# Two transformer blocks in one kernel: the first expansion by Strassen's scheme too, and the modulation rows in other stages

### What does this kernel compute?

```python
def depthwise_conv(x, w, b):          # 3 taps along the tokens, per channel
    ...
    return y + b

def conv_glu(h, w_up, conv_w, conv_b, w_down):        # first block
    gate, val = jnp.split(h @ w_up, 2, axis=-1)       # 1024 -> 2 x 2816
    gate = depthwise_conv(gate, conv_w, conv_b)
    return (jax.nn.silu(gate) * val) @ w_down

def swiglu(h, w_in, w_out):                           # second block
    a, b = jnp.split(h @ w_in, 2, axis=-1)
    return (jax.nn.silu(a) * b) @ w_out

# second block
mod = (c_act @ ada_w[i] + ada_b[i])[:, None, :]       # 1024 -> 6 x 1024
sh1, sc1, g1, sh2, sc2, g2 = jnp.split(mod, 6, axis=-1)
h = rmsnorm(x, mix_norm_pre[i]) * (1.0 + sc1) + sh1   # ahead of the attention
...
h = rmsnorm(x, ffn_norm_pre[i]) * (1.0 + sc2) + sh2   # ahead of swiglu
```

### Which lines change?

The first expansion's last 20 blocks go by the same seven products as the second's. A class holds what differs between the two stages: first block, semaphore counts, buffers. In the first expansion ScalarE's centre tap reads the gate sum and writes another buffer, VectorE's two outer taps follow, then SiLU, and GpSimd makes the gated product. In both expansions one low part more goes from VectorE to GpSimd, the fourth sum lies in SBUF instead of a PSUM bank, and the third sum shares its bank with the copied quarter. The contraction's first two blocks are rounded by quarters in place of whole, as the last Strassen block's slots come free; VectorE makes the low parts of one of them and GpSimd those of the other. The 24 modulation rows are taken thus: six during the output projection of the first block, six within the first expansion (one in each third turn), four in the contraction, and eight in the second block's projection to keys, values and queries.

```diff
-SEVEN0, SEVENS = B_UP2 + 2, 20
+SEVENS, FIRSTS = 20, (B_UP + 2, B_UP2 + 2)
+QUARTERED = tuple(b + SEVENS + k for b in FIRSTS for k in range(2))
...
+        sum1, sum2, sum3, a21, sum4 = ps[0][:, :], ps[1][:, :], ps[7][:, :], ps[7][:, :], ysq_buf[:, :]
         product_at = [ps[bank][:, col:col + 256] for bank, col in ((4, 0), (5, 256), (5, 0), (6, 0), (4, 256), (6, 256), (5, 0))]
-        p1_copy, p5_copy, u3, u4 = ([ada[:, 2048 * u + 256 * k:2048 * u + 256 * k + 256] for u in range(2)] for k in range(4))
-        gate_sum, value_sum = ([ada[:, 2048 * u + 512 * k:2048 * u + 512 * k + 512] for u in range(2)] for k in (2, 3))
-        USED0, HIGH0, LOW0 = used_after(SEVEN0 - 1), high_after(SEVEN0 - 1), low_after(SEVEN0 - 1)
-
-        def raw_quarter(n, q):
-
-            return w_raw[(SEVEN0 + n) % 2][:, 512 * q:512 * q + 512]
-
-        def slot_source(n, p):
-
-            return (raw_quarter(n, 0), sum2, raw_quarter(n, 1), sum3, sum1, sum4, raw_quarter(n, 3))[p]
+        BY_POOL, BY_DVE = {0: 1, 2: 2, 5: 3, 6: 4}, {1: 1, 3: 2, 4: 3}
...
+        up1 = Stage(B_UP + 2, 32, 0, True, 6144, 24576, A(24576, 4096))
+        up2 = Stage(B_UP2 + 2, 88, 1, False, 11264, 7168, ada[:, :])
...
+        ROW_AT = (*range(12), *range(20, 24), *range(12, 20))
+        ROW_TURN = {q: 2 + 3 * (q - 6) for q in range(6, 12)}
...
+            def weighed(st, n, i=0):
+
+                pool.wait_ge(tap_silu, 17 + 22 * st.order + n + 2 * i)
+                pool.wait_ge(seven_more, 40 * st.order + 2 * n + 2 + 4 * i)
+                pool.wait_ge(seven_sum, 80 * st.order + 4 * n + 4 + 8 * i)
+                nc.gpsimd.tensor_tensor(HID[:, bass.ds(n + 2 + 2 * i, 1), :].rearrange("p a n -> p (a n)"), st.conv_out[n % 2], st.value[n % 2],
+                                        ALU.mult).then_inc(tile_free, 2)
+
+            def pool_turn(st, n, i=0, weigh=True):
+                low_slot(st, n + 1, 0, i)
+                low_slot(st, n + 1, 2, i)
+                if st.conv and weigh:
+                    weighed(st, n - 1, i)
+                more_sums(st, n, i)
+                low_slot(st, n + 1, 5, i)
+                low_slot(st, n + 1, 6, i)
+
+            def pool_sevens(st):
+                low_slot(st, 0, 0)
+                low_turned(st, 2)
+                low_turned(st, 0)
+                low_slot(st, 0, 2)
+                low_turned(st, 3)
+                low_slot(st, 0, 5)
+                low_slot(st, 0, 6)
+                pool_turn(st, 0, weigh=False)
+                pool_turn(st, 1)
+                with pool.Fori(0, 8) as i:
+                    pool_turn(st, 2, i)
+                    pool_turn(st, 3, i)
...
+                more_sums(st, 19)
+                b = st.first + SEVENS + 1
+                for q in range(4):
+                    if q == 3 and st.conv:
+                        weighed(st, 19)
+                    pool.wait_ge(hi_done, high_after(b - 1) + q + 1)
+                    if q == 3:
+                        pool.wait_ge(lo_done, low_after(b - 1))
+                    part = slice(512 * q, 512 * q + 512)
+                    last = nc.gpsimd.tensor_tensor(w_lo[b % 2][:, part], w_raw[b % 2][:, part], w_hi[b % 2][:, part], ALU.subtract)
+                last.then_inc(lo_done, 1)
...
-            lows(B_UP + 2, 28)
+            pool_sevens(up1)
+            lows(B_DOWN + 2, 6)
...
+            def seven(st, n, i=0):
+
+                for p in range(7):
+                    if p in BY_POOL:
+                        pe.wait_ge(lo_done, st.low + 4 * n + BY_POOL[p] + 8 * i)
+                    else:
+                        pe.wait_ge(seven_low, st.dve + 1 + 3 * n + BY_DVE[p] + 6 * i)
+                    if n == 0 and p in (3, 4, 6):
+                        pe.wait_ge(t_low, 3 * st.order + {3: 1, 4: 2, 6: 3}[p])
+                    if n and p == 0:
+                        pe.wait_ge(seven_snap, 40 * st.order + 2 * n + 4 * i)
+                    if n and p == 1:
+                        pe.wait_ge(seven_sum, 80 * st.order + 4 * n + 8 * i)
+                    if p == 4:
+                        pe.wait_ge(seven_snap, 40 * st.order + 2 * n + 1 + 4 * i)
+                    if p in (5, 6):
+                        pe.wait_ge(seven_sum, 80 * st.order + 4 * n + (2 if p == 5 else 1) + 8 * i)
+                    hi, lo = (st.part[part][p].rearrange("p (k n) -> p k n", k=4) for part in range(2))
+                    x_hi, x_lo = operand[p]
+                    for k in range(4):
+                        for m, (w, x) in enumerate(((hi, x_hi), (hi, x_lo), (lo, x_hi))):
+                            last = nc.tensor.matmul(product_at[p], w[:, k], x[:, k], start=k == 0 and m == 0, stop=k == 3 and m == 2)
                     last.then_inc(half_used, 1)
...
-            tiles(B_UP + 2, F_UP + 4, 9)
-            last_turn(B_UP + 20, F_UP + 40)
+            sevens(up1)
...
+            def center_tap(st, n, i=0):
+                act.wait_ge(seven_sum, 80 * st.order + 4 * n + 3 + 8 * i)
+                act.wait_ge(seven_more, 40 * st.order + 2 * n + 2 + 4 * i)
+                j = bass.ds(n + 2 + 2 * i, 1)
+                nc.scalar.activation(st.conv_out[n % 2], st.gate[n % 2], ACT.Identity, bias=fconv[:, 3, j], scale=fconv[:, 1, j]).then_inc(tap_done, 1)
+
+            def gate_silu(st, n, i=0):
+                if st.conv:
+                    act.wait_ge(seven_taps, n + 1 + 2 * i)
+                else:
+                    act.wait_ge(seven_sum, 80 * st.order + 4 * n + 3 + 8 * i)
+                buf = (st.conv_out if st.conv else st.gate)[n % 2]
+                nc.scalar.activation(buf, buf, ACT.Silu).then_inc(tap_silu, 1)
+
+            def act_turn(st, n, i=0, copy=True, silu=True):
+                for p in range(7):
+                    if p == 0:
+                        snapshot(st, n, p, st.p1_copy, i)
+                    if p == 4:
+                        snapshot(st, n, p, st.p5_copy, i)
+                    if p == 6:
+                        if copy:
+                            copy_a21(st, n + 2, i)
+                        if st.conv:
+                            center_tap(st, n, i)
+                        else:
+                            gate_silu(st, n, i)
+                    high_slot(st, n + 1, p, i)
+                    if p == 2 and st.conv and silu:
+                        gate_silu(st, n - 1, i)
...
+            def quarter_high(b, q, used):
+                sem_in, loaded = raw_in[b % 2], 16 * (b // 2 + 1)
+                act.wait_ge(sem_in, loaded)
+                act.wait_ge(half_used, used)
+                part = slice(512 * q, 512 * q + 512)
+                nc.scalar.activation(w_hi[b % 2][:, part], w_raw[b % 2][:, part], ACT.Copy).then_inc(hi_done, 1)
+
+            def last_act_turn(st):
+                b = st.first + SEVENS
+                for p in range(7):
+                    used = st.used + 7 * 19 + p + 1
+                    if p == 0:
+                        snapshot(st, 19, p, st.p1_copy)
+                    if p == 4:
+                        snapshot(st, 19, p, st.p5_copy)
+                    if p == 6:
+                        if st.conv:
+                            center_tap(st, 19)
+                        else:
+                            gate_silu(st, 19)
...
+            def outer(st, n):
+                dve.wait_ge(tap_done, 16 + 22 * st.order + n + 1)
+                outer_taps(st.conv_out[n % 2], st.gate[n % 2], fconv, slice(n + 2, n + 3), S, seven_taps)
+
+            def gated_sums(st, n, i=0):
+
+                dve.wait_ge(tap_silu, 17 + 22 + n + 2 * i)
+                dve.wait_ge(seven_more, 40 * st.order + 2 * n + 2 + 4 * i)
+                dve.wait_ge(seven_sum, 80 * st.order + 4 * n + 4 + 8 * i)
+                nc.vector.tensor_tensor(HID[:, bass.ds(n + 2 + 2 * i, 1), :].rearrange("p a n -> p (a n)"), st.gate[n % 2], st.value[n % 2],
+                                        ALU.mult).then_inc(tile_free, 2)
+
+            def finish(st, n, i=0):
+                if st.conv:
+                    outer(st, n)
+                else:
+                    gated_sums(st, n, i)
+
+            def dve_turn(st, n, i=0):
+                if n:
+                    left_value(st, n - 1, i)
+                first_sums(st, n + 1, i)
+                last_sums(st, n + 1, i)
+                if n:
+                    finish(st, n - 1, i)
+                left_gate(st, n, i)
+                low_slot(st, n + 1, 1, i)
+                third_sum(st, n, i)
+                low_slot(st, n + 1, 3, i)
+                low_slot(st, n + 1, 4, i)
+                right_gate(st, n, i)
...
+                left_value(st, 18)
+                finish(st, 18)
+                left_gate(st, 19)
+                b = st.first + SEVENS
+
+                def quarter_low(q):
+                    dve.wait_ge(hi_done, high_after(b - 1) + q + 1)
+                    part = slice(512 * q, 512 * q + 512)
```

(193 more changed lines are left out.)

394 lines of the change are left out of this document (167 added, 227 removed).

### What does the profiler show before the change?

How to read it: one execution, slowest core, us unless ns; L and a number is a source line. 1 busy time by engine, 2 the same in 40 slices (tenths; PEclk the granted TensorE clock), 3 DMA queues, 4 the chain that set the end, 5 groups by cost and what they waited for, 6 DMA issues and landing times.

```text
span 1334.8 us, 20078 instructions
## 1 busy us (share of the span) xinstructions
PE 1279.5 (96%) x7184; PEld 1061.4 (80%) x7184; DVE 706.2 (53%) x1326; ACT 625.3 (47%) x1113; POOL 604.3 (45%) x516
## 2 busy tenths in 40 slices
PE   8999999999999999999999999999989999998998
PEld 1688888676787888888888778766868999996886
DVE  2576652668436444443532371686368888871113
ACT  3712445686335323322323464687375656552232
POOL 0334243268243544444655824354515555545561
PEclk9999999899898999999999989899999999999999
DMA  9417548041142555555323412110302232332221
GB/s 391 184 67 257 207 149 175 0 149 43 64 165 105 203 189 189 193 194 202 139 93 110 156 64 87 40 49 33 126 1 96 94 123 96 104 116 95 94 95 63
DMA packets 27405, 166.80 MB, mean 125 GB/s; under 512 B 2976, under 2 KB 5280, under 8 KB 8656
## 3 DMA queue, kind: packets, MB, share of 16 engines
q1 hardware_dynamic: 25328, 151.31, 32.6%
q10 hardware_dynamic: 2016, 14.68, 3.0%
HBM read 163.85 MB, written 6.32 MB: 127 GB/s over the span
## 4 chain that ended last, share of the span: by engine, by line
PE 83%; DVE 7%; ACT 4%; DMA 3%; issue 2%; POOL 1%; SPq 0%; ACTq 0%; DVEq 0%; POOLq 0%
PE bank L297 38%; PE bank L1749 14%; PE bank L356 12%; PE bank L333 6%; DMA ada_ring<-ada_dram 2%; DVE ada_ring L2196 1%; PE bank L1441 1%; PE bank L1413 1%; PE bank L569 1%; PE bank L583 1%; PE bank L760 1%; PE bank L555 1%; DVE arena L2261 1%; DMA w_raw<-w_dram 1%; PE bank L736 1%
## 5 line engine op out<-in xcount | busy, mean ns | idle before, releaser
L290 POOL TENSOR_TENSOR w_lo<-w_raw,w_hi 128x512 fp32r<-128x512 f32 x248 | 343.7, 1417 | 463.8 <-ACT w_hi L281 463.8
L297 PE MATMUL bank<-h_hi,w_hi 128*128 128x512 f32 x768 | 305.0, 397 | 7.0 <-DVE h_lo L472 4.3
L297 PE MATMUL bank<-h_lo,w_hi 128*128 128x512 f32 x768 | 302.5, 394 | 0.0
L297 PE MATMUL bank<-h_hi,w_lo 128*128 128x512 f32 x768 | 302.2, 394 | 0.0
L281 ACT ACTIVATE w_hi<-w_raw 128x2048 fp32r<-128x2048 f32 x65 | 124.5, 1915 | 216.4 <-PE bank L297 91.0
L297 PEld LDWEIGHTS bank<-h_hi,w_hi 128*128 128x128 f32 x768 | 146.3, 190 | 38.3 <-issue 7.1
L297 PEld LDWEIGHTS bank<-h_hi,w_lo 128*128 128x128 f32 x768 | 146.3, 190 | 31.0
L297 PEld LDWEIGHTS bank<-h_lo,w_hi 128*128 128x128 f32 x768 | 146.3, 190 | 29.2
L1371 POOL TENSOR_TENSOR w_lo<-w_raw,w_hi 128x512 fp32r<-128x512 f32 x60 | 79.0, 1317 | 102.8 <-ACT w_hi L2107 102.8
L1749 PE MATMUL bank<-arena_rounded,w_hi 128*128 128x256 f32 x640 | 113.3, 278 | 0.2 <-DVE w_lo L2549 0.2
L2389 DVE TENSOR_TENSOR h_lo<-arena,h_hi 128x1024 fp32r<-128x1024 f32 x22 | 31.8, 1455 | 137.1 <-ACT h_hi L1943 129.8
(11 more groups left out here) (315 smaller groups left out, 2545.9 us busy)
## 6 DMA issues: line engine op xcount, KB each, us to landing
w_raw<-w_dram SPq DMA_DIRECT2D x92, 1024.0 KB, 4.8
ada_ring<-ada_dram SPq DMA_DIRECT2D x30, 1024.0 KB, 4.8
ada_ring<-ada_dram ACTq DMA_DIRECT2D x14, 1024.0 KB, 4.9
arena<-ada_dram SPq DMA_DIRECT2D x4, 1024.0 KB, 9.5
arena<-x_dram SPq DMA_DIRECT2D x2, 2048.0 KB, 11.6
bias_copies<-bias_rows SPq DMA_DIRECT2D x1, 4096.0 KB, 17.7
arena<-bias_copies SPq DMA_DIRECT2D x4, 768.0 KB, 5.7
ada_ring<-rpb_dram SPq DMA_DIRECT2D x16, 128.0 KB, 9.2
```

The source lines that it names most:

```text
L290: last = nc.gpsimd.tensor_tensor(w_lo[b % 2][:, part], w_raw[b % 2][:, part], w_hi[b % 2][:, part], ALU.subtract)
L297: last = nc.tensor.matmul(bank[:, :], w[:, ft, k, :], x[:, k, :], start=k == first and m == 0, stop=k == final and m == 2)
```

### How long did it take before?

| | |
|---|---|
| median of three runs | 1332.73 us (1330.62 to 1333.67) |
| profiled execution, its own time | 1336.58 us |
| span of the trace | 1334.8 us |
| TensorE (PE) busy | 1279.5 us, 96% |
| VectorE (DVE) busy | 706.2 us, 53% |
| ScalarE (ACT) busy | 625.3 us, 47% |
| GpSimd (POOL) busy | 604.3 us, 45% |
| low part of 128 x 512 by VectorE in the second expansion | 0.688 us |
| granted TensorE clock, mean | 0.98 |

### Faster or slower?

The kernel now needs 3.3% more time.

The kernel became slower: 1377.5 us (1375.8 to 1378.9) against 1333.2 (four executions each), a ratio of 1.0329 with a 95% interval of 1.0311 to 1.0347. The profiled execution has a span of 1374.4 us, 39.6 more than before. Busy time over the span: TensorE 1268.8 us (92%), VectorE 844.1 (61%), ScalarE 694.4 (51%), GpSimd 704.8 (51%); mean granted TensorE clock 0.965. TensorE has less to do than before (1279.5 us) and waits more.

A forecast was written before the change was run, and what follows sets the result against it. The prediction took TensorE to set the pace in both expansions, with VectorE the tight one. Its terms, -21.6 - 4 + 3 + 1.5 + 4 = -17, gave 1316 us, range 1306 to 1328.

The forecast's parts named there:

- The moved rows ride in other stages on a VectorE that is idle half the time there: 0.: Modulation rows moved to other stages: VectorE is idle half the time there, so they cost 0.
- The six turns with a row need some 10.4 us and may slip: +4.: First expansion, VectorE: a row is two instructions of 1.2 us; +4 us for turns with a row and longer taps.
- The durations of VectorE's pieces: First expansion, VectorE: 1.2 us for each of a row's two instructions, 0.75 a tap; 7.8 of 9.7 us a block.
- Twenty blocks at 9.7 us in place of 10.8: -21.6.: First expansion, TensorE: twenty blocks go from plain form to Strassen's scheme, 1.08 us less each, 21.6 us off the path.
- Its tail: First expansion's end: taps, SiLU and product come after the last matmul, +1.5 us.
- The start: First expansion's start: it now also gets the scheme's stall, 2.8 us in the second expansion, +3 us.
- The second expansion's end: Wait of 5.1 us for GpSimd's low part: by quarters, half on VectorE, some 4 us of it goes.
- The strongest way to the other side: First expansion: taps take 1.25 us, VectorE needs 10.9 us a block, about 1335 us; slower at all had chance 0.06.
- GpSimd held too: First expansion: GpSimd goes from 5.4 to 8.0 us a block with one more low part and the product, and holds.

### Why was the prediction wrong?

The prediction was 1316 us, 17 less than before; the kernel took 1377.5, 44.3 more. The cause is the new places of the second modulation's rows, in VectorE's program and in the queue of transfers, and not Strassen's scheme. With the 20 moved rows and their loads left out and all else as changed, the kernel took 1314.6 us; the rows cost 62.9 us, and what is left of the change gains 17.8.

- "The moved rows ride in other stages on a VectorE that is idle half the time there: 0." This step failed, with a true premise: VectorE was idle. Leaving out the six rows in the output projection gave 20.4 us back, and leaving out the eight in the second block's projection gave 17.9. The idle time was time in which it waited for the next tile, and what it does with each tile holds the next step of another engine. In the output projection VectorE came to the first row before its transfer had landed and stood for 7.0 us, and for 8.4 us at the fifth; meanwhile finished tiles lay in PSUM, ScalarE waited up to 14 us for VectorE's residual sum before it could square it and round the next weights, GpSimd waited for the rounded weights, and TensorE stood still for 13.5 us. With transfers and waits kept and only the dot products of these six rows left out, the kernel took 1369.0 us, 8.5 less; without the six rows at all it took 1357.1. So dot products and transfers share the 20.4 us, some 9 to 12 each. The wait at the fifth row was in part of the kernel's own making: its transfer is issued behind the load of a weight block, and that load needs a buffer that GpSimd freed only at 394.0 us, with the low part that had been held up as told; the row landed at 401.4. In the second block's projection VectorE's copy that frees two PSUM banks for the attention's first score products stood behind the last row, and TensorE waited 16.3 us for it. Of the time before that copy VectorE stood 14.5 us at three rows' transfers (2.8, 5.9 and 5.9), each again issued behind a weight block's load; no run took these waits apart from the dot products there.

  An instruction of VectorE did not pass one that waited: while the row's transfer was on its way, the sums for tiles already done stood behind it. The Trainium skill says in "PSUM — Partial Sum Buffer", section "Engine vs sequencer instructions", that the queues of ScalarE, VectorE and GpSimd are strictly first in, first out; the trace agrees, with these 7.0 and 8.4 us.

- "The six turns with a row need some 10.4 us and may slip: +4." The step asked about VectorE's throughput, and the size was off by a factor of six: with those six rows left out the kernel took 1352.8 us, 24.7 less. What counted was the length of one piece of work at that place. The row stood between two sums; the second of them frees a bank that TensorE needs 2.8 us after the first can start. The row took 4.6 us there (508.7 to 513.3), and TensorE stood 2.6 us, six times, 15.6 in all. Behind five of the six stalls the granted clock fell to 0.50 for some 3 us; over 20 us it was about 0.91 in place of 1.00, and a product took 128 ns in place of 115.6: about 136 x 12.4 ns = 1.7 us more for each. The sum, 15.6 + 5 x 1.7 = 24.1 us, is what the expansion lost (239.3 us against 215.2 without these rows). With the same rows cut in two halves, each at the end of its own turn, the kernel took 1358.6 us and 18.9 us came back, though VectorE was busier in the same stretches (18.0 of 20 us against 16.6 on average).

- The durations of VectorE's pieces were taken from a stage with less work on GpSimd: 2 x 1.2 us for a row, 0.75 for a tap. In the new stage the mean dot product took 1.76 us (1.22 and 2.31 within one row), the first tap 1.13, and an addition of two elements 1.09 where it had been 0.16. All of these read SBUF alone; a sum with one input in PSUM kept its 0.69. The slow ones start while a subtraction on GpSimd runs. The second tap, which reads SBUF alone too, started in a gap of GpSimd's and kept 0.75. A row's first dot product was already running when the subtraction began: it kept its 1.22, and the subtraction took 2.04 us in place of 1.30. In the kernel before, the rows of the first expansion read from 445 to 500 us lay in gaps of GpSimd's altogether. The Trainium skill has this in "GPSIMD Engine Reference", section "1. Specifications": GpSimd's SBUF interfaces are shared with VectorE, with contention when a VectorE instruction has two SBUF inputs. The trace agrees, with 2.31 against 1.22 us. No run here took GpSimd's work away, so how much of the 24.7 us comes by this lengthening was not measured. An estimate from the trace: at the length that a row had in the output projection (2.5 us, 377.4 to 379.9) the row from 508.7 would have ended at 511.2 and the left value sum at 511.6 in place of 513.7, and TensorE would have stood some 0.5 us in place of 2.6. Much of each stall can so be the lengthening; the halves show that short pieces avoid it even so.

- "Twenty blocks at 9.7 us in place of 10.8: -21.6." Right in mechanism and pace (173 products in 20 us). The first expansion without rows took 215.2 us against 228.6, a gain of 13.4. Its tail was mis-sized: predicted +1.5, measured a wait of 4.6 us for VectorE's last low part, and behind it a contraction of 78.0 us in place of 75.6, with a granted clock of 0.85 in its first 17.5 us. The start was sized well: two waits of 2.9 us together against +3.

- The second expansion's end was given -4; from its last product to the end of the kernel 3.7 us were gained, and the wait there fell from 5.1 to 2.7. Its start gained too, a wait of 2.8 us fell to 0.4, which the prediction did not have.

- The strongest way to the other side was named as VectorE running out of time in the first expansion (10.9 us a block, 1335 us), with taps of 1.25 us each. The first tap came near, at 1.13, the second stayed at 0.75, and VectorE was busy 16.4 of 20 us without rows, 8.0 us a block. Its throughput was not the limit: without rows, no stall was seen in steady turns at all. GpSimd held too: busy 16.2 of 20 us, 7.8 us a block. (Its load before was given as 5.4 us a block; 32.4 us in 60 at 9.7 us a block make 5.2.)

### What carries over to other kernels?

Idle time of an engine that follows another tile by tile is not room for foreign work. Before moving work there, look at what stands behind it in that engine's program, how long the next engine can wait for that, and whether the data is certain to be there; place it in pieces shorter than that slack, and take their length from a stage with the same neighbours. If an operand comes by a transfer, the piece belongs where it has long landed, or the whole in-order stream waits for it; and the transfer should not be issued behind a load that waits for the very chain that the piece can hold up.

### What did the runs show of the hardware?

- A stall of 2.6 us mostly cost more than itself: behind five of six, TensorE's granted clock fell to 0.50, the lower of its two levels (1.2 and 2.4 GHz), and was back at 1.00 within some 6 us of the stall's end, about 1.7 us more of product time. The first of the six left it at 1.00. In the output projection the clock fell to 0.50 during the stall of 13.5 us (380.7 to 394.2); until 397.3 products lasted 0.63 us in place of 0.39 and followed each other every 0.43 us in place of 0.23.
- With the rows in halves TensorE's gaps were 0.4 us each, it was busy 19.6 of 20 us, and the granted clock stayed at 1.00.
- The small addition on VectorE (128 x 2) took either 0.16 or about 1.1 us: 0.16 where GpSimd was idle (403.8 us), 1.09 where it was in its subtractions (408.3 and 512.2).
- VectorE's and GpSimd's instructions that read SBUF alone delayed each other one by one: the one that had started kept its time (a dot product 1.22 us), the one that came to it grew (a subtraction from 1.30 to 2.04, the next dot product from 1.22 to 2.31).
